# Comparing a quarter of the gate rows with the key itself instead of a running key difference

### Which function is being tuned?

```python
q = (xt @ w_q).reshape(T, PEER_HEADS, 2, PEER_HALF)
s = jnp.einsum('thpd,hpkd->thpk', q, sub_keys)
s_top, i_top = lax.top_k(s, PEER_TOPK)
cand = s_top[:, :, 0, :, None] + s_top[:, :, 1, None, :]
best, pos = lax.top_k(cand.reshape(T, PEER_HEADS, kk), PEER_TOPK)
eid = jnp.take_along_axis(cand_id, pos, axis=-1)     # i_top[0] * 128 + i_top[1]
gate = jax.nn.softmax(best, axis=-1)
act = gelu(einsum('td,thkd->thk', xt, u_tab[eid]))
out = einsum('thk,thkd->td', gate * act, v_tab[eid])
```

### What was edited?

In pairs with m % 8 equal to 1 or 3, VectorE makes A itself: for each of the eight tokens one `tensor_scalar` compares the column numbers with the token's first keys (one per partition) and multiplies by the weights. No difference is made for these pairs; the next pair's difference steps over them, by eight tokens, with a second matrix `steps8_r`, and is issued one pair earlier. For that the first keys are also turned (two more transposes a layer, into the same bank as the second keys) and copied to `selt` by one copy of 512 columns instead of 256.

```diff
+    own_compare = lambda m: m % 8 in (1, 3)
+    compared = lambda m: sum(not own_compare(x) for x in range(m + 1))
...
             def distances_of(m):
                 first = m % 16 == 0
+                steps = c.steps8_r if m % 16 and own_compare(m - 1) else c.steps_r
...
-                                    bc(c.steps_r[rows, t % P:t % P + 4], 2, P),
+                                    bc(steps[rows, t % P:t % P + 4], 2, P),
...
                 for tt in range(NT):
-                    ins = pe.transpose(c.ps[:, 4 + x, tt * P:(tt + 1) * P], c.sel[:, 1 + x, tt, :], c.ident[:])
+                    if x == 0:
+                        pe.transpose(c.ps[:, 4, tt * P:(tt + 1) * P], c.sel[:, 0, tt, :], c.ident[:])
+                        ins = pe.transpose(c.ps[:, 4, T + tt * P:T + (tt + 1) * P], c.sel[:, 1, tt, :], c.ident[:])
+                    else:
+                        ins = pe.transpose(c.ps[:, 5, tt * P:(tt + 1) * P], c.sel[:, 2, tt, :], c.ident[:])
...
                 if g % 2 and g + 1 < QUADS:
-                    pe.wait_ge(a_ready, g + 1)
-                    distances_of((g + 1) // 2)
+                    m = (g + 1) // 2
+                    if own_compare(m):
+                        pe.wait_ge(a_ready, g + 1)
+                        distances_of(m + 1)
+                    elif not own_compare(m - 1):
+                        pe.wait_ge(a_ready, g + 1)
+                        distances_of(m)
...
-            dve.tensor_copy(c.selt[:, 1, :], c.ps[:, 4, 0:T]).then_inc(selt_ready, 1)
+            dve.tensor_copy(c.selt[:, 0:2, :].rearrange("p s t -> p (s t)"), c.ps[:, 4, :]).then_inc(selt_ready, 1)
...
             def weighted_rows(g):
-                dve.wait_ge(dist_ready, g // 2 + 1)
+                if own_compare(g // 2):
+                    for x in (g, g + 1):
+                        for q in range(4):
+                            t = token(x) + q
+                            ins = dve.tensor_scalar(A[x % 4][:, q, :], c.iota[:], c.selt[:, 0, t:t + 1],
+                                                    c.selt[:, 2, t:t + 1], ALU.is_equal, ALU.mult)
+                        ins.then_inc(a_ready, 1)
+                    return
+                dve.wait_ge(dist_ready, compared(g // 2))
...
+                dve.tensor_copy(c.steps8_r[:, 0:8], c.ident[:, 0:8])
+                dve.tensor_tensor(c.steps8_r[:, 8:P], c.ident[:, 8:P], c.ident[:, 0:P - 8], ALU.subtract)
```

More of the change, by code:

```diff
@@ L3163, in allocate @@
     spare = sb("spare", [P, D])
-    c.steps_r, c.iota_r, c.shares_r = (ctx.enter_context(nc.sbuf_tensor(n, [P, P], F32R))[:]
-                                       for n in ("steps_r", "iota_r", "shares_r"))
+    c.steps_r, c.steps8_r, c.iota_r, c.shares_r = (ctx.enter_context(nc.sbuf_tensor(n, [P, P], F32R))[:]
+                                       for n in ("steps_r", "steps8_r", "iota_r", "shares_r"))
     at = nc.sbuf_base
```

### What did one profiled run look like?

The page is one execution under the profiler, slowest core; times in us unless marked ns, Lnnn a source line. Parts: engine busy times, 40 slices in busy tenths (PEclk is TensorE's granted clock), DMA queues, the critical chain, the costliest instruction groups (busy, mean ns, idle before and its releaser), DMA issues. The chain is left out here.

```text
span 3504.6 us, 58494 instructions
## 1 busy us (share of the span) xinstructions
PE 3317.8 (95%) x20878; PEld 2893.4 (83%) x20878; DVE 2304.3 (66%) x4420; ACT 1476.7 (42%) x2283; POOL 352.0 (10%) x394
## 2 busy tenths in 40 slices
PE   6899999999988899999999997989889999999998
PEld 5788899999977588899999986578578889999996
DVE  4687666666656588666666665556558766666665
ACT  3336444444445326444444433333433644444444
POOL 0156000000000047100000000000015600000000
PEclk9899999999999699999999998999999999999999
DMA  5321555555544131355555545100242155555553
GB/s 211 150 79 40 185 190 186 185 191 182 190 162 159 74 120 49 133 186 190 186 185 190 182 163 185 63 1 1 96 157 73 48 187 185 186 189 183 191 183 143
DMA packets 127131, 511.71 MB, mean 146 GB/s; under 512 B 14625, under 2 KB 15521, under 8 KB 119713
## 3 DMA queue, kind: packets, MB, share of 16 engines
q1 hardware_dynamic: 127008, 510.09, 40.5%
HBM read 508.99 MB, written 1.05 MB: 146 GB/s over the span
## 5 line engine op out<-in xcount | busy, mean ns | idle before, releaser
L615 PE MATMUL ps<-xh,uhigh 128*128 128x256 f32 x2976 | 843.3, 283 | 0.2 <-DVE ulow L1046 0.2
L617 PE MATMUL ps<-xh,ulow 128*128 128x256 f32 x2976 | 842.2, 283 | 0.0
L616 PE MATMUL ps<-xl,uhigh 128*128 128x256 f32 x2976 | 842.0, 283 | 0.0
L615 PEld LDWEIGHTS ps<-xh,uhigh 128*128 128x128 f32 x2976 | 569.9, 191 | 15.0 <-issue 1.4
L616 PEld LDWEIGHTS ps<-xl,uhigh 128*128 128x128 f32 x2976 | 569.9, 191 | 14.4 <-issue 1.4
L617 PEld LDWEIGHTS ps<-xh,ulow 128*128 128x128 f32 x2976 | 569.9, 191 | 0.0
L1046 DVE TENSOR_TENSOR ulow<-stream,uhigh 128x1024 fp32r<-128x1024 f32 x330 | 404.4, 1225 | 217.4 <-ACT uhigh L777 216.3
L777 ACT CAST uhigh<-stream 128x1024 fp32r<-128x1024 f32 x336 | 352.8, 1050 | 454.0 <-DMA stream<-in_u 454.0
L641 PE MATMUL ps<-vhigh,chigh 128*128 128x512 f32 x1536 | 479.5, 393 | 3.0 <-DVE vlow L1062 3.0
L641 PE MATMUL ps<-vlow,chigh 128*128 128x512 f32 x1536 | 476.0, 391 | 0.0
L641 PE MATMUL ps<-vhigh,clow 128*128 128x512 f32 x1536 | 474.5, 390 | 0.0
(11 more groups left out here) (520 smaller groups left out, 4409.7 us busy)
## 6 DMA issues: line engine op xcount, KB each, us to landing
stream<-in_u SPq DMA_DIRECT2D x369, 512.0 KB, 4.2
stream<-in_v SPq DMA_DIRECT2D x369, 512.0 KB, 3.5
big<-in_wq SPq DMA_DIRECT2D x24, 1152.0 KB, 6.4
stream<-in_ab_w_in SPq DMA_DIRECT2D x4, 2048.0 KB, 11.2
stream<-in_c_w_qf SPq DMA_DIRECT2D x16, 512.0 KB, 3.6
stream<-in_c_w_ig SPq DMA_DIRECT2D x4, 2048.0 KB, 8.1
big<-in_w_gates SPq DMA_DIRECT2D x4, 2048.0 KB, 7.9
spare<-in_u SPq DMA_DIRECT2D x15, 512.0 KB, 3.7
```

The costliest lines, as they stand in the source:

```text
L615: pe.matmul(out, high[:, cols], c.xh[:, k, :], start=k == 0, stop=False)
L616: pe.matmul(out, high[:, cols], c.xl[:, k, :], start=False, stop=False)
L617: ins = pe.matmul(out, low[:, cols], c.xh[:, k, :], start=False, stop=k == KD - 1)
```

### How fast was the old version?

| view | value |
|---|---|
| profiled execution | 3506.34 us, span 3504.6 us |
| TensorE busy over the span | 3317.8 us (95%) |
| VectorE | 2304.3 us (66%) |
| ScalarE | 1476.7 us (42%) |
| GpSimd | 352.0 us (10%) |
| gate stages | about 250 to 330, 1342 to 1422 and 2699.5 to 2779.5 us |
| mean granted TensorE clock | 0.972 |

### What was expected?

It took VectorE to set the pace of the changed pairs and the plain-row pairs between them: minus 8 to plus 11 us over 24 pairs, some 0.3 us a stage start, a little for GpSimd, giving 3508 us, range 3494 to 3530.

### Did it help?

New time over old: 1.0035, so close to no change.

The changed kernel took 3517.45 us in the median of six runs (3513.75 to 3519.93), the kernel before 3504.66 us in the runs beside it: a ratio of 1.0035, 95% interval 1.0025 to 1.0045. It is slower by some 12.8 us. Correspondingly the profiled span grew from 3504.6 to 3517.4 us.

A forecast was written before the change was run, and what follows sets the result against it.

The forecast's parts named there:

- At most 11.5 us off TensorE: Gate stages: dropping the difference from 8 of 32 pairs in each of three stages saves TensorE at most 24 x 0.48 us.
- A changed pair ends between 0.35 us earlier and 0.45 us later: Gate stages, VectorE setting the pace: each changed pair's end shifts this much, minus 8 to plus 11 us over 24 pairs.
- The price of an instruction: VectorE in changed pairs: each short 128x128 row instruction estimated at 0.2 to 0.3 us, eight taking 1.6 to 2.4 us.
- the middle, 3508 us: Whole kernel: the forecast time, the middle of the estimates with a little added for GpSimd, in a range 3494 to 3530.
- the strongest way to slower: Gate stages: short instructions and GpSimd's comparisons delay each other in SBUF, 1 us a pair, 24 us, 3530 us; slower overall: 0.40.
- The wider copy and the added turn: Start of each gate stage: the added turn and the wider copy cost some 0.3 us each time.

### Why was the prediction wrong about the cause and near on the time?

**The main cause.** In the 24 changed pairs VectorE makes the rows A with eight short instructions instead of two long ones, some 1.04 us longer (2.32 against 1.28 us in one such pair). They stand in VectorE's queue behind a gating: VectorE multiplies an earlier product into the held part of the gate, and for that it waits for a copy by ScalarE that comes late (VectorE stood idle 1.02 us before, 0.65 us after). That idle time takes up room into which the longer rows could have gone, and TensorE then waits for the rows: 3.8 us a stage, 0.48 us for each changed pair. The greater part of the loss needs both, the length and the place. With the same eight instructions, but half of them moved ahead of the waiting gating, the kernel took 3505.16 us instead of 3517.45 us. With the two long instructions put back in the changed pairs (on other banks, so that the rows are not the gate's) and everything else as changed, it took 3505.22 us. With the difference products put back on TensorE and the eight instructions kept, it took 3516.88 us, so the loss is VectorE's alone. With the order of the change and ScalarE relieved of 1.28 us in each of its quads, so that its copies came earlier, it took 3505.29 us; but the same relief took the kernel before to 3500.36 us. So of some 12 us about 7 us go with the late copies, and 4.9 us stay where the copies are early on both sides.

**"At most 11.5 us off TensorE."** The prediction took the removed products, 0.48 us a pair, off what a changed pair needs. This is the step that failed. The products did go, but their time wasn't on the path: with them gone and VectorE's load as before the kernel took 3505.22 us, a ratio of 1.0001 (0.9991 to 1.0011), and the stages 79.8 us instead of 80.0 us. TensorE's busy share, 78.66 of 80 us, was read as the limit; the trace had beside it 8.7 us in which VectorE waited for ScalarE's copies in the first stage. Relieving ScalarE alone made the kernel before 5.4 us faster, with stages of 78.4 us, shorter than that busy time, and TensorE counted as busy for 76.9 us there with the same products. So something besides TensorE's work held the stage. The runs point to the chain from rows to product to copy to gating to the next rows; how long one turn of that chain takes by itself was not measured.

**"A changed pair ends between 0.35 us earlier and 0.45 us later."** The price of an instruction was right: 0.294 us where 0.2 to 0.3 us was estimated. The sum was not. It set VectorE's busy time against TensorE's need, and so put VectorE's idle time in front of the rows at nothing; and it credited the 0.48 us of the products. Measured, 12.8 us over 24 pairs are 0.53 us a pair, beyond the upper end. Hence the middle, 3508 us, was 9.4 us too low. That the range held 3517.45 us is in part luck: its upper part, up to 3530 us, was there for GpSimd, which was called the strongest way to slower and did little.

**That the short instructions and GpSimd would hold each other up.** The prediction's strongest way to slower set this at 1 us a pair, 3530 us in all. The traces show a hold-up, on VectorE's side alone and much smaller. GpSimd's comparisons took 0.674 us in the mean after and 0.675 us before. Of the 192 short instructions of the profiled execution, the 75 that began in the first 0.2 us of a GpSimd comparison lasted 0.40 us in the mean; the 102 that began 0.3 to 0.5 us into one, or while GpSimd stood idle, lasted 0.334 us. Here are short instructions of two pairs (ns, least/median/longest) and GpSimd's comparisons around them; in the second pair GpSimd stood idle for 0.49 us:

```profile
L1025 DVE TENSOR_SCALAR spare<-consts,stream x8: 333/362/400, 295.0 to 296.9; 128x128 f32<-128x128 f32 x8
294.54 2.96 POOL L1127 TENSOR_SCALAR stream<-consts,stream 128x128 f32<-128x128 f32 x5
...
L1025 DVE TENSOR_SCALAR spare<-consts,stream x5: 334/335/394, 300.5 to 301.6; 128x128 f32<-128x128 f32 x5
300.12 1.22 POOL L1127 TENSOR_SCALAR stream<-consts,stream 128x128 f32<-128x128 f32 x2
```

All that the short instructions last beyond 0.334 us adds up to 5.4 us, 0.23 us a pair. By itself it doesn't make the loss: with half of the rows moved ahead of the waiting gating it is 6.1 us, and that kernel took 3505.16 us. The full change with GpSimd relieved was not tried. The Trainium skill, SBUF — State Buffer, "Who interferes with whom", says that VectorE's `tensor_scalar` can take the shared port pair and then blocks GpSimd and is blocked by it; the trace shows no such blocking for a whole instruction, and whether the instruction ran in that mode no row tells.

**The wider copy and the added turn.** Estimated at 0.3 us a stage. The wider copy took 0.69 us instead of 0.42 us, and from its start to the end of the copy behind it 1.43 us passed instead of 1.23 us: 0.2 us, near the estimate and too little for the loss.

**What stays open.** Not all is paid by place. With ScalarE relieved on both sides the full change is still 4.9 us slower than the kernel before (3505.29 against 3500.36 us), 1.6 us a stage, so there the longer rows cost by themselves. Whether the kernel before would gain from rows between its gatings too isn't known; relief of that wait gave it 5.4 us. And which wait ends last when the eight products of a stage are gone isn't settled: GpSimd alone was relieved (79.6 us), ScalarE alone (77.9 against 78.4 us), both together were not tried.

### What carries over to other kernels?

An engine that is 98% busy in a stage need not be what sets its end: before taking work off it, look for the cycle of waits that goes through the other engines, here VectorE's wait for ScalarE's copies, and ask what the freed engine would wait for next. When work is lengthened on an engine, look at the wait in front of it in that engine's queue: an instruction that needs nothing of what is waited for belongs ahead of that wait, and here that place was worth 12 us while the instructions stayed the same. Many short instructions for one long one pay the fixed price each time: here half the columns still took 0.275 us apiece, against 0.294 us.

### What did the hardware show that was not expected?

Most of the short comparison's price doesn't depend on its columns: in the mean 0.294 us for 128 columns and 0.275 us for 64, one after the other, from SBUF with two scalar operands, while a 512-column instruction from PSUM took 0.64 us (1.27 us for two). Four tokens so cost 1.18 us instead of 0.64 us. These means hold the delays by GpSimd; while GpSimd stood idle the short instructions followed each other at 0.256 us with 128 columns and at 0.223 us with 64, so there 64 columns more cost 0.033 us. The Trainium skill, VectorE: DVE Perf Modes, "The TRN2 errata", says that VectorE's instructions from SBUF pay a fixed extra latency each, and advises tiles of 512 elements or more; the two lengths of this case agree with a price that is mostly fixed.

The short VectorE instructions were longer only near the start of a GpSimd comparison: 0.40 us instead of 0.334 us when they began in its first 0.2 us, and 0.334 us when they began 0.3 to 0.5 us into it.
